# Gathering each distinct row of the second expert table once, after all rows of the first

### Which function is being tuned?

```python
D_MODEL, SEQ, PEER_HEADS, N_KEYS, PEER_TOPK = 2048, 256, 8, 128, 16   # N_EXPERTS = 128 * 128

def peer_layer(x, wq, keys1, keys2, u_tab, v_tab):
    q = einsum("bsd,de->bse", x, wq).reshape(B, S, PEER_HEADS, 2, PEER_HALF)
    s1 = einsum("bshc,kc->bshk", q[..., 0, :], keys1)
    s2 = einsum("bshc,kc->bshk", q[..., 1, :], keys2)
    v1, i1 = top_k(s1, PEER_TOPK); v2, i2 = top_k(s2, PEER_TOPK)
    cand = v1[..., :, None] + v2[..., None, :]        # 16 x 16
    cidx = i1[..., :, None] * N_KEYS + i2[..., None, :]
    vals, pos = top_k(cand, PEER_TOPK); ids = take_along_axis(cidx, pos)
    gates = softmax(vals)
    ug, vg = u_tab[ids], v_tab[ids]                   # two gathers
    h = einsum("td,tkd->tk", x, ug)
    return einsum("tk,tkd->td", gelu(h) * gates, vg)

f = peer_layer(x, peer_wq, peer_keys1, peer_keys2, peer_u, peer_v)
e = sigmoid(x @ ple_gate_w) * (p @ ple_w)
x = layer_norm(ALPHA * x + f + e, ln2_g, ln2_b)
```

### Which lines change?

Order of the gathers and the search for shared rows.

All 32 `u` tiles are now gathered ahead of all 32 `vexp` tiles. The 4096 expert numbers of a core are laid out in every partition: ScalarE scales the identity by each column of numbers (32 copies), TensorE sums the partitions with a matrix of ones (8 matmuls of 128x512, placed between the `pleg` units), ScalarE copies the banks out. VectorE searches each partition's numbers in that row (four `max_index`, over 2048 and 4096 elements), which gives the first slot that holds the same expert. A slot that isn't the first gets a row number out of bounds, and the gather of the second table leaves such rows out. TensorE then needs, for each tile, a matrix that adds up the weights of all picks that share a row: it is built behind the last dot by 32 matmuls of 128x128 by 128x32 from one-hot matrices (`SPREADS`, `WHICH`) which VectorE makes from the found slots. The Gelu is taken over 16 columns at once. The units of `BASE` (gated input embedding plus residual) are computed between two dots. Dense loads stay as they were.

```diff
@@ -70,9 +70,7 @@
     order += [("bpool", 7)] + gates[:-4] + [("v", m) for m in range(8)] + gates[-4:]
     for name, n in (("battn", 8), ("wout", KD), ("wq", KD), ("plew", 2), ("pleg", KD)):
         order += [(name, m) for m in range(n)]
-    for j in range(TILES - 2):
-        order += [("u", j), ("vexp", j)]
-    order += [(name, j) for name in ("u", "vexp") for j in (TILES - 2, TILES - 1)]
+    order += [(name, j) for name in ("u", "vexp") for j in range(TILES)]
     return order
 
 
@@ -222,15 +220,21 @@
...
-        SEL = sb("expert_weights", [P, 4, T])
+        WGT = sb("expert_weight", [P, TILES])
...
+        SEL = part(XT[:, :, :], "p k s -> p (k s)", 0, TILES, T)
+        WHICH = part(XT[:, :, :], "p k s -> p (k s)", TILES * T, T, TILES)
...
+        ALLIDS = XT.rearrange("p k s -> p (k s)")
+        SPREADS = (part(SPARE, "p c -> p c", 0, TOPK, P), part(KT[:, :, :], "p h s -> p (h s)", 0, TOPK, P))
...
@@ -410,18 +438,32 @@
 
         @block.gpsimd
         def _(pool):
+            nc.gpsimd.iota(LANE[:, :], [[1, P]], base=0, channel_multiplier=0,
+                           allow_small_or_imprecise_dtypes=True)
+            nc.gpsimd.iota(SLOT[:, :], [[P, TILES]], base=0, channel_multiplier=1,
+                           allow_small_or_imprecise_dtypes=True).then_inc(lanes_ready, 1)
             pool.wait_ge(xt_act, KD // 4)
             pool.wait_ge(xt_dve, KD // 4)
             nc.gpsimd.tensor_copy(XOWN.rearrange("p b (n t) -> p b n t", n=NQ),
                                   XT[:, :, OWN].rearrange("p (n b) t -> p b n t", n=NQ)).then_inc(own_ready, 1)
-            for n in range(DENSE, len(STREAM)):
-                name, j = STREAM[n]
-                if j % TOPK == 0 and name == "u":
+            for j in range(TILES):
+                n = AT["u", j]
+                if j % TOPK == 0:
                     pool.wait_ge(ids_ready, j // TOPK + 1)
                 wait_slot(pool, n)
                 pool.indirect_dma_start(
-                    RING[:, n % SLOTS, :], None, a["peer_u" if name == "u" else "peer_v"],
+                    RING[:, n % SLOTS, :], None, a["peer_u"],
                     bass.IndirectOffsetOnAxis(ap=IDS[:, j // TOPK, j % TOPK:j % TOPK + 1], axis=0),
+                ).then_inc(expert_in[n % SLOTS], 16)
+
+            pool.wait_ge(rows_ready, 1)
+            for j in range(TILES):
+                n = AT["vexp", j]
+                wait_slot(pool, n)
+                pool.indirect_dma_start(
+                    RING[:, n % SLOTS, :], None, a["peer_v"],
+                    bass.IndirectOffsetOnAxis(ap=VIDS[:, j:j + 1], axis=0),
+                    bounds_check=EXPERTS - 1, oob_is_err=False,
                 ).then_inc(expert_in[n % SLOTS], 16)
 
 
@@ -695,15 +737,57 @@
             pe.wait_ge(rep_dve, 1)
             for k in range(2):
                 quad(("plew", k), PT[:, k, :], PLEW_BANK, k == 0, k == 1)
+
+            def row_of_ids(b):
+
+                if b == 0:
+                    pe.wait_ge(ones_ready, 1)
+                    pe.wait_ge(peer_sb, 1)
+                pe.wait_ge(diag_ready, b + 1)
+                if b >= 6:
+                    pe.wait_ge(all_ids, b - 5)
+                mm(PS[:, ID_BANKS[b], :], ONES[:, :],
+                   SPREADS[b // 4][:, 4 * (b % 4):4 * (b % 4 + 1), :].rearrange("p c q -> p (c q)"),
+                   start=True, stop=True).then_inc(ids_mm, 1)
+
+            def turn_strips(x, at):
+
+                for hm in range(NQ):
+                    strip = slice(hm * T, (hm + 1) * T)
+                    r = mm(PS[strip, OWNER_BANK, at:at + TILES], x[strip, :], IDENT[strip, strip],
+                           start=True, stop=True, skip_group_check=True)
+                return r
+
             for k in range(KD):
                 quad(("pleg", k), turned(X1T, k), PLEG_BANK, k == 0, k == KD - 1)
-
+                if k in (5, 6, 7, 8):
+                    row_of_ids(2 * (k - 5))
+                    row_of_ids(2 * (k - 5) + 1)
+                if k == KD - 2:
+
+                    pe.wait_ge(owner_ready, 1)
+                    pe.wait_ge(all_ids, 8)
+                    for f in range(2):
+                        r = turn_strips(OWNER[:, f, :], f * TILES)
+                    r.then_inc(owner_turned, 1)
 
             pe.wait_ge(base_ready, 1)
             residual(BASE, EXPERT_BANK)
+
+            pe.wait_ge(weights_ready, 1)
+            turn_strips(WGT, 2 * TILES).then_inc(weights_turned, 1)
+            pe.wait_ge(spread_ready, 1)
+            for t in range(T):
+                if t % TOPK == 0:
+                    pe.wait_ge(which_ready, t // TOPK + 1)
+                r = mm(PS[:, SEL_BANKS[t // TOPK], (t % TOPK) * TILES:(t % TOPK + 1) * TILES],
+                       SPREADS[t // TOPK][:, t % TOPK, :], WHICH[:, t, :], start=True, stop=True)
+                if t % TOPK == TOPK - 1:
+                    r.then_inc(sel_mm, 1)
+            pe.wait_ge(sel_act, 1)
+            pe.wait_ge(sel_dve, 1)
             for j in range(TILES):
-                pe.wait_ge(sel_ready, j + 1)
-                quad(("vexp", j), SEL[:, j % 4, :], EXPERT_BANK, False, j == TILES - 1)
+                quad(("vexp", j), SEL[:, j, :], EXPERT_BANK, False, j == TILES - 1)
             ln_stats(1)
 
 
@@ -810,16 +894,28 @@
             copy(SC[:, :, :, :].rearrange("p i f k -> p (i f k)"), PS[:, PEER_BANK, :]).then_inc(peer_sb, 1)
 
             for i in range(2):
+                act.wait_ge(ids_ready, i + 1)
+                for rank in range(TOPK):
+                    r = copy(SPREADS[i][:, rank, :], IDENT, scale=IDF[:, i * TOPK + rank:i * TOPK + rank + 1])
+                    if rank % 4 == 3:
+                        r.then_inc(diag_ready, 1)
                 act.wait_ge(picks_in, i + 1)
                 nc.scalar.activation(GATE[:, i, :], GATE[:, i, :], ACT.Exp, accum_out=GSUM[:, i:i + 1]) \
                     .then_inc(pick_exp, 1)
+            for b in range(8):
+                act.wait_ge(ids_mm, b + 1)
+                copy(ALLIDS[:, b * QW:(b + 1) * QW], PS[:, ID_BANKS[b], :]).then_inc(all_ids, 1)
             nc.scalar.preload_act_table(ACT.Sigmoid)
             act.wait_ge(unit_done, USED["pleg", KD - 1])
             nc.scalar.activation(SIG[:, :], PS[:, PLEG_BANK, :], ACT.Sigmoid).then_inc(ple_gate, 1)
             nc.scalar.preload_act_table(ACT.Gelu)
-            for j in range(TILES):
-                act.wait_ge(dots_done, j + 1)
-                nc.scalar.activation(GE[:, j:j + 1], H[:, j:j + 1], ACT.Gelu).then_inc(gelu_done, 1)
+            for i in range(2):
+                half = slice(i * TOPK, (i + 1) * TOPK)
+                act.wait_ge(dots_done, (i + 1) * TOPK)
+                nc.scalar.activation(GE[:, half], H[:, half], ACT.Gelu).then_inc(gelu_done, 1)
+            act.wait_ge(sel_mm, 1)
+            copy(SEL[:, :, 0:TOPK].rearrange("p j t -> p t j"),
+                 PS[:, SEL_BANKS[0], :].rearrange("p (t j) -> p t j", t=TOPK)).then_inc(sel_act, 1)
             nc.scalar.preload_act_table(ACT.Sqrt)
             std_of(4)
 
@@ -1038,19 +1136,46 @@
             for i in range(2):
                 ch.tag(v.tensor_scalar(GATE[:, i, :], GATE[:, i, :], GSUM[:, i:i + 1], None, ALU.mult))
 
-
-            dve.wait_ge(ple_gate, 1)
-            ch.link(v.tensor_tensor(SIG[:, :], SIG[:, :], PS[:, PLEW_BANK, :], ALU.mult))
-            v.scalar_tensor_tensor(out=BASE, in0=X1[:, :], scalar=ALPHA, in1=SIG,
-                                   op0=ALU.mult, op1=ALU.add).then_inc(base_ready, 1)
-
-            def weigh(j):
-
-                dve.wait_ge(gelu_done, j + 1)
-                if j >= 4:
-                    dve.wait_ge(unit_done, USED["vexp", j - 4])
-                v.tensor_scalar(SEL[:, j % 4, :], SAME_T[:, 0:T], GE[:, j:j + 1],
-                                GATE[:, j // TOPK, j % TOPK:j % TOPK + 1], ALU.mult, ALU.mult).then_inc(sel_ready, 1)
+            for i in range(2):
+
+                dve.wait_ge(all_ids, 4 * (i + 1))
+                for lo in (0, 8):
+                    at = slice(i * TOPK + lo, i * TOPK + lo + 8)
+                    ch.tag(v.max_index(FIRST[:, at], IDF[:, at], ALLIDS[:, 0:(i + 1) * TOPK * P]))
+            ch.wait()
+            ch.tag(v.tensor_copy(FIRSTF, FIRST[:, :]))
+            ch.tag(v.tensor_scalar(FAB[:, 0, :], FIRST[:, :], P - 1, None, ALU.bitwise_and))
+            ch.tag(v.tensor_scalar(FAB[:, 1, :], FIRST[:, :], 7, None, ALU.logical_shift_right))
+            ch.wait()
+            v.tensor_copy(OWNER, FAB[:, :, :]).then_inc(owner_ready, 1)
+            dve.wait_ge(lanes_ready, 1)
+            ch.link(v.tensor_tensor(FIRSTF, FIRSTF, SLOT[:, :], ALU.not_equal))
+            ch.link(v.scalar_tensor_tensor(out=ROWF, in0=FIRSTF, scalar=float(EXPERTS), in1=IDF[:, :],
+                                           op0=ALU.mult, op1=ALU.add))
+            v.tensor_copy(VIDS[:, :], ROWF).then_inc(rows_ready, 1)
+            dve.wait_ge(owner_turned, 1)
```

(73 more changed lines are left out.)

### Where does the old version spend its time?

One profiled execution on the slowest core, in us unless ns is written; L12 is line 12 of the kernel. 1 busy time (PEld: TensorE's weight loads), 2 busy tenths in 40 slices (PEclk: granted clock), 3 DMA queues, 4 the chain that ended last, 5 costly groups with the idle time before them and its releaser, 6 DMA issues.

```text
span 636.3 us, 4953 instructions; the slowest of 8 cores (627.1 to 636.3 us)
## 1 busy us (share of the span) xinstructions
PE 391.1 (61%) x2098; PEld 139.9 (22%) x2098; DVE 146.6 (23%) x289; ACT 49.9 (8%) x116; POOL 82.9 (13%) x69
## 2 busy tenths in 40 slices
PE   0689999999988987565565574323266432332323
PEld 0423366765732352010010020000000000000000
DVE  2600000000021220000020029000069534444344
ACT  0202010000031213000010010000010000000001
POOL 0000000000000000000000002111148875222000
PEclk9976888888886886565557566555555555555555
DMA  8999999999999999999999999999979999999993
GB/s 225 330 336 344 331 344 343 330 332 342 343 341 337 331 335 342 340 333 343 342 338 345 328 348 328 339 330 345 323 262 310 342 344 342 348 330 308 343 336 136
DMA packets 30062, 207.89 MB, mean 327 GB/s; under 512 B 4036, under 2 KB 4432, under 8 KB 5076
## 3 DMA queue, kind: packets, MB, share of 16 engines
q1 hardware_dynamic: 19584, 139.73, 65.1%
q0 software_dynamic: 9216, 67.11, 31.2%
q10 hardware_dynamic: 1240, 0.73, 0.5%
HBM read 207.30 MB, written 0.26 MB: 326 GB/s over the span
## 4 chain that ended last, share of the span: by engine, by line
DMA 47%; PE 33%; POOL 8%; another core or an unknown queue 5%; issue 3%; DVE 2%; SPq 1%; ACT 0%; POOLq 0%; DVEq 0%
DMA ring<-in_wq 11%; PE ps L515 11%; PE ps L438 10%; POOL ring L422 8%; DMA ring<-in_pleg 7%; DMA ring<-in_peer_u,experts 7%; DMA ring<-in_peer_v,experts 7%; DMA ring<-in_poolq 5%; DMA ring<-in_battn 5%; DMA ring<-in_wout 5%; PE ps L612 3%; PE ps L492 2%; PE ps L495 1%; PE ps L452 1%
## 5 line engine op out<-in xcount | busy, mean ns | idle before, releaser
L438 PE MATMUL ps<-ring,expert_weights 128*32 128x512 f32 x256 | 61.9, 1059 | 98.0 <-DMA ring<-in_peer_v,experts 64.3
L438 PE MATMUL ps<-ring,probs 128*32 128x512 f32 x256 | 55.9, 974 | 70.6 <-DMA ring<-in_pleg 54.8
L422 POOL DMA_INDIRECT ring<-in_peer_u,experts x32 | 42.4, 1326 | 416.6 <-DVE experts L1033 359.1
L1060 DVE SCALAR_TENSOR_TENSOR ring<-ring,x_rows 128x2048 f32<-128x2048 f32 x32 | 73.2, 2289 | 65.7 <-DMA ring<-in_peer_u,experts 65.7
L515 PE MATMUL ps<-x_t,ring 128*128 128x256 f32 x256 | 69.4, 440 | 0.0
L515 PEld LDWEIGHTS ps<-x_t,ring 128*128 128x128 f32 x256 | 56.2, 222 | 16.3 <-issue 6.7
L422 POOL DMA_INDIRECT ring<-in_peer_v,experts x32 | 39.4, 1230 | 57.3 <-PE ps L438 31.1
L438 PE MATMUL ps<-ring,own_t 128*32 128x512 f32 x256 | 39.5, 726 | 2.7 <-DMA ring<-in_gate 2.7
L438 PEld LDWEIGHTS ps<-ring,expert_weights 128*32 128x32 f32 x256 | 7.0, 140 | 152.8 <-DVE expert_weights L1052 142.0
L438 PE MATMUL ps<-ring,k_t 128*32 128x512 f32 x128 | 27.5, 961 | 16.0 <-DMA ring<-in_wout 16.0
L438 PEld LDWEIGHTS ps<-ring,probs 128*32 128x32 f32 x256 | 6.8, 139 | 118.5 <-DMA ring<-in_pleg 80.4
(11 more groups left out here) (170 smaller groups left out, 240.2 us busy)
## 6 DMA issues: line engine op xcount, KB each, us to landing
ring<-in_gate SPq DMA_DIRECT2D x32, 1024.0 KB, 30.9
ring<-in_poolq SPq DMA_DIRECT2D x16, 1024.0 KB, 33.8
ring<-in_wout SPq DMA_DIRECT2D x16, 1024.0 KB, 33.8
ring<-in_wq SPq DMA_DIRECT2D x16, 1024.0 KB, 33.6
ring<-in_pleg SPq DMA_DIRECT2D x16, 1024.0 KB, 45.0
ring<-in_k SPq DMA_DIRECT2D x8, 1024.0 KB, 30.4
ring<-in_bpool SPq DMA_DIRECT2D x8, 1024.0 KB, 26.7
ring<-in_v SPq DMA_DIRECT2D x8, 1024.0 KB, 33.3
```

What stands on the lines that cost most here:

```text
L422: pool.indirect_dma_start(RING[:, n % SLOTS, :], None, a["peer_u" if name == "u" else "peer_v"], bass.IndirectOffsetOnAxis(ap=IDS[:, j // ...
L438: r = mm(PS[n * T:(n + 1) * T, bank, :], stationary, RING[:, s, n * QW:(n + 1) * QW], start=start, stop=stop, skip_group_check=True)
L1060: v.scalar_tensor_tensor(out=u, in0=u, scalar=1.0, in1=XREP, op0=ALU.mult, op1=ALU.mult, accum_out=H[:, j:j + 1]).then_inc(dots_done, 1)
```

### How long did it take before?

| quantity | value |
|---|---|
| time, median of 3 runs | 634.15 us (633.77 to 634.47) |
| the profiled execution, its own time | 638.14 us |
| its span, slowest core (4) | 636.3 us |
| spans of the 8 cores | 627.1 to 636.3 us |
| busy: PE, DVE, ACT, POOL | 391.1, 146.6, 49.9, 82.9 us |
| bytes moved by DMA | 207.89 MB, 327 GB/s over the span |
| queue of SyncE (dense loads) | 139.73 MB, 65.1% of the 16 engines' span |
| queue of GpSimd (gathers) | 67.11 MB, 31.2% |
| mean granted TensorE clock | 0.640 on core 4, 0.637 to 0.671 over the cores |

### Faster or slower?

New time over old: 0.9765, so faster.

| quantity | before | after |
|---|---|---|
| time, median | 634.31 us (633.77 to 636.43, 4 runs) | 620.00 us (618.15 to 621.13, 4 runs) |
| ratio to before | | 0.9765, 95% interval 0.9732 to 0.9799 |
| again, on another occasion | 633.89 us | 621.25 us, ratio 0.9811 (0.9795 to 0.9827) |
| span of the slowest core | 636.3 us (core 4) | 616.3 us (core 5) |
| queue of GpSimd | 67.11 MB | 62.22 MB |

The kernel is 12.6 to 14.3 us faster. The profiled executions of the two kernels took 638.14 and 618.15 us and so lie further apart than the medians; a difference between their traces overstates the gain by some 6 us. First the page of the kernel after: GB/s in 40 slices, DMA packets, and GpSimd's queue.

A forecast was written before the change was run, and what follows sets the result against it. The prediction took DMA to bound the kernel from the gathers on; fewer bytes would gain 11 us with a slow PE or 20 with a fast one, taken as 14, giving 620 us, range 607 to 632.

The forecast's parts named there:

- DMA is the bound: From the start of the gathers the core is bound by its DMA engines, late in that stage 99% busy at 323 GB/s.
- Rows saved: Second table's gather: 15 to 25% of the rows repeat, 20% in the middle, minus 20 us of transfer.
- DMA's end at 603 us: End of the second table's gathers: DMA alone would end near 603 us.
- The search is hidden: Before the dots: four index searches take about 13 us on DVE, which sat idle 67 us there.
- The weights behind the last dot: Dots end near 539 us, building the weights takes about 16 us, PE begins the second table near 555 us.
- A slow TensorE or a fast one: Second table's matmuls: gain 11 us with a slow PE, 20 with a fast one; 14 taken.
- the first sum: Slow PE: the second table's 32 tiles at 1.97 us each, from near 555 us, end at 618; gain 11 us.
- the case with a fast TensorE: Second table's dense matmuls lift the clock towards 1.23 us per tile, 39.5 us for 32; gain 20 us.
- The slower outcome: Second table: skipped rows cost as much as copied, PE starts at 565 us or later, giving 640 us; slower 0.11.

### Why was the prediction right, and which of its terms were off?

The forecast was 620 us, 14 us less than before, because fewer bytes cross a path that is full. The measured times are 620.00 and 621.25 us. The mechanism held; that the number is exact is luck, as shown below. The main cause is the one forecast: the core moves 4.89 MB less (GpSimd's queue 62.22 MB instead of 67.11), which at 335 GB/s is 14.6 us, and the time fell by 14.3 and 12.6 us. With everything of the change kept but all 4096 rows gathered again, the kernel took 632.61 us beside 633.61 before, ratio 0.9993 (0.9973 to 1.0013).

**DMA is the bound: held.** The DMA share is 0.97 to 1.00 in the 20 us windows from 460 to 600 us, at 313 to 347 GB/s (one core, the slowest). On the rate, the Trainium skill (HBM Reference, Specifications (TRN2)) states an effective 358 GB/s per core where both cores of a pair stream. The trace agrees in kind: with all eight cores streaming, the slices of the core stay between 311 and 350 GB/s after the first two and before the last. That is why fewer bytes count, and a better order of the same bytes does not.

**Rows saved: the mis-sized term.** The prediction took 20% of the second table's rows as shared, 20 us, and DMA's end at 603 us. It is 14.6%: 598 packets that turned small, 4.89 of 33.55 MB. The last gather landed at 607.7 us. The 603 did not follow from the prediction's own terms either: the last landing before, 626.6 us, less 20 us is 606.6, and an end at 603 would have made the gain about 24 us and not 20. Uniform draws would give 11.5%, so the likeness of tokens and the common keys, which the prediction gave as reasons for more, can account for 3 points and not for 8.

**The search is hidden: held.** Four searches took 13.4 us (13 were forecast), between the picks and the first dots. The forecast took them from 418 ns for a search of 256 elements without saying how; in proportion that would be 20 us. The trace has 2.29 us over 2048 and 4.42 us over 4096 elements, that is 1.04 ns for an element and about 150 ns for each search. The one-hot matrices were ready at 458.0 us, not 463, and the dots began at once.

**The weights behind the last dot: hidden, by a margin that was not worked out.** The new order leaves the weights of all tiles to be built behind the last dot. The prediction put the start of the second table's matmuls at 555 us, since it began the dots at 463 us and gave each 2.37 us. The dots run at 2.21 us each (530.2 - 458.0 us, less 1.4 us for the base between them, for 32), end at 530.2, and TensorE begins at 547.0, 16.8 us later, where about 16 were forecast. The 13.8 us of selection matmuls (the 32 that build the weight matrices) cost no DMA time, because a ring of 15 slots is in flight. When they were doubled, the DMA engines were idle 5.5 us between 560 and 570 us and the kernel took 626.70 us, 5.5 to 8.4 us more by the ratios to before. So the kernel after lies short of the point at which this step would show, by less than the 13.8 us that were put in.

**A slow TensorE or a fast one: it was the fast one.** The prediction had two sums, 11 us gained if a tile costs 1.97 us at the low clock and 20 us if the clock rises, and took 14 between them. That step failed: the measured gain is no mean of the two. In the first sum TensorE's matmuls set the end, from 555 us with 63 us for 32 tiles. They began at 547.0, and even 63 us from there end at 610 (an estimate), 1 us behind the last tile as measured, 608.9. And TensorE did not stay slow. It was busy 18.85 of 20 us from 540 us on and was granted the upper of its two levels, 2.4 GHz, within that stretch (0.50 from 545 to 550 us, 0.74 in the next 5 us, 1.00 from 555 to 565). It did its first thirteen tiles in 14.1 us, caught up with the gathers at 561 us, and then waited for them 17 us in all, with the clock back at 0.50 to 0.84 in short windows, which no longer mattered. The Trainium skill (TensorE: Matmul & The Clock Gate, What's actually happening) describes the low level as the resting state, which activity lifts. The trace agrees in part: 0.50 while TensorE stood nearly idle from 460 to 520 us, 1.00 within the dense run of tiles. But the selection matmuls ran without a pause before it, 13.8 us and 27.5 us when doubled, and the clock stayed at 0.50 throughout. The measured gain of 14.3 us is thus the case with a fast TensorE, 20 us, less 5.4 us for rows that were not shared. The forecast had too high a share of rows and then took off 6 us for a slow TensorE that did not set the end. Two errors that offset each other gave the exact number.

**The slower outcome did not come.** For an end at 640 us the prediction had skipped rows cost as much as copied ones, and TensorE start the second table at 565 us or later behind a DMA that had stalled. With about 57% of the rows skipped (rows 8192 and up left out of the gather, 19.03 MB less than before) the kernel took 596.14 us. It also showed the limit: the DMA engines were idle about 19.6 us between 520 and 580 us, and TensorE, beginning at 545.3 us, set the end, but for some 7 us in which the trace doesn't show what held it. The late start did come about with the selection matmuls doubled, at 563.7 us, and cost 5.5 to 8.4 us, not 20.

**The order is not the cause.** The kernel before with its gathers reordered and the base moved, but no shared rows, took 631.92 us, ratio 0.9988 (0.9966 to 1.0009). With the base put back ahead of the first dot, the kernel after took 622.83 us beside 621.25; this moved the first dot by 1 us on average and TensorE's start not at all, so it is a weak test of the earlier dots. What a core loses from 460 to 480 us differs from core to core (a DMA share of 0.81 and 0.97 on two cores of the same execution before), so the trace of one core does not price it. Nor does it go with the kernel alone: the mean over the eight cores was 0.89 before, and 0.95 and 0.88 in two executions of the kernel after. Whether 1 or 2 us of the gain come from this gap stays open.

### What carries over to other kernels?

Where DMA is full from end to end, price a change by its bytes first, and the other engines' new work only by whether it outlasts what the ring has in flight. Reordering the same bytes moved nothing here; 14.6% fewer rows of one of two tables moved 2%. A serial step placed between two streams was free up to that reserve here (some 11 us more of it, by estimate) and then showed. Measure the margin by doubling the step, since a chain of waits lists the step either way.

### What did the runs show of the hardware?

- A row out of bounds in an indirect gather still leaves a packet: 30062 packets before and after, 598 of them now under 512 B. Its transfer time is saved: with 4.89 MB less the time fell by 12.6 to 14.3 us, and with all rows gathered again it was back at 632.61 us beside 633.61.
- FIND_INDEX8 (the index search) has a fixed part and a part for each element: 418 ns over 256 elements before, 2.29 us over 2048 and 4.42 us over 4096 after. That is 1.04 ns for an element and about 150 ns for each search.
- A 128x128 by 128x32 float32 matmul with a new stationary matrix each time took 432 ns at the clock 0.50 (32 of them, 64 records, in 13.83 us), and weight loads filled the same time (PEld busy 13.70 us).
- TensorE's record can be busy without a pause while the clock stays at 0.50: 27.5 us of these matmuls, when each was done twice, didn't raise it. The dense run of 128x512 matmuls behind them did.
- The dot's accumulator read (83 ns) overlaps the next dot: 32 dots of 2287 ns ran at a pitch of 2.21 us.
